# A hybrid decoder step: the single tokens' new recurrent state, made in quarters behind the delta rule

**Profile.** How to read it: one execution, slowest core, us unless ns; L and a number is a source line. 1 busy time by engine, 2 the same in 40 slices (tenths; PEclk the granted TensorE clock), 3 DMA queues, 4 the chain that set the end, 5 groups by cost and what they waited for, 6 DMA issues and landing times.

```text
span 958.9 us, 21255 instructions
## 1 busy us (share of the span) xinstructions
PE 931.3 (97%) x8658; PEld 877.0 (91%) x8658; DVE 514.8 (54%) x716; ACT 400.1 (42%) x694; POOL 237.0 (25%) x140
## 2 busy tenths in 40 slices
PE   6999999999997998999999999999999999999997
PEld 6999999998986776678899999999999999999997
DVE  5237598988887644332256657743443344334444
ACT  7435545556753455422222334422442145124433
POOL 2006975667779002000000004570000000000000
PEclk9999999999997999999999999999999999999999
DMA  8666696676686388679634942323333332253312
GB/s 251 175 229 209 206 305 191 194 221 194 202 261 195 100 253 275 217 239 294 198 89 133 284 119 82 107 79 102 89 88 89 98 98 88 88 150 113 94 37 89
DMA packets 184173, 156.50 MB, mean 163 GB/s; under 512 B 9217, under 2 KB 146123, under 8 KB 183702
## 3 DMA queue, kind: packets, MB, share of 16 engines
q1 hardware_dynamic: 165126, 141.33, 48.0%
q10 hardware_dynamic: 18968, 14.07, 4.8%
HBM read 146.51 MB, written 8.95 MB: 162 GB/s over the span
## 4 chain that ended last, share of the span: by engine, by line
PE 89%; DVE 4%; ACT 2%; POOL 2%; DMA 1%; issue 1%; SPq 1%; ACTq 0%; DVEq 0%
PE ps L462 72%; PE ps L2152 3%; PE ps L2161 3%; PE ps L2004 2%; PE ps L1823 2%; POOL ring L775 1%; PE ps L1971 1%; PE ps L2174 1%; PE ps L1994 1%; PE ps L2228 1%; DMA w_raw<-in_w_in 1%; PE ps L2181 1%; DVE lg L1277 1%; PE ps L1861 1%; DVE w_low L451 1%
## 5 line engine op out<-in xcount | busy, mean ns | idle before, releaser
L462 PE MATMUL ps<-xh,w_high 128*128 128x256 f32 x1216 | 256.8, 292 | 1.3 <-DVE w_low L451 0.9
L462 PE MATMUL ps<-xl,w_high 128*128 128x256 f32 x1216 | 245.4, 283 | 0.0
L462 PE MATMUL ps<-xh,w_low 128*128 128x256 f32 x1216 | 245.2, 283 | 0.0
L451 DVE TENSOR_TENSOR w_low<-w_raw,w_high 128x1024 fp32r<-128x1024 f32 x123 | 161.4, 1312 | 149.9 <-ACT w_high L446 149.6
L446 ACT ACTIVATE w_high<-w_raw 128x1024 fp32r<-128x1024 f32 x124 | 131.2, 1058 | 260.2 <-PE ps L462 258.8
L462 PEld LDWEIGHTS ps<-xh,w_high 128*128 128x128 f32 x1216 | 187.8, 189 | 17.9 <-issue 13.0
L462 PEld LDWEIGHTS ps<-xh,w_low 128*128 128x128 f32 x1216 | 189.1, 189 | 0.0
L462 PEld LDWEIGHTS ps<-xl,w_high 128*128 128x128 f32 x1216 | 189.0, 189 | 0.0
L775 POOL TENSOR_TENSOR ring<-ring,qb 128x1024 f32<-128x1024 f32 x64 | 153.0, 2414 | 109.0 <-DVE mtqk L1292 52.1
L462 PE MATMUL ps<-ml,w_high 128*128 128x256 f32 (+1 forms) x640 | 128.9, 283 | 0.0
L462 PE MATMUL ps<-mh,w_low 128*128 128x256 f32 (+1 forms) x640 | 128.9, 283 | 0.0
(11 more groups left out here) (378 smaller groups left out, 1117.6 us busy)
## 6 DMA issues: line engine op xcount, KB each, us to landing
ring<-in_cache_k SPq DMA_DIRECT2D x128, 256.0 KB, 3.2
ring<-in_cache_v SPq DMA_DIRECT2D x128, 256.0 KB, 3.5
w_raw<-in_w_in SPq DMA_DIRECT2D x66, 256.0 KB, 4.1
w_raw<-in_w_up SPq DMA_DIRECT2D x64, 256.0 KB, 3.1
w_raw<-in_w_down SPq DMA_DIRECT2D x64, 256.0 KB, 2.9
w_raw<-in_w_in ACTq DMA_DIRECT2D x24, 256.0 KB, 4.3
w_raw<-in_w_out SPq DMA_DIRECT2D x16, 256.0 KB, 3.3
ht_dram<-ht ACTq DMA_DIRECT2D x1, 2080.0 KB, 15.0
```

The lines of the kernel that those rows point to most:

```text
L451: dve.tensor_tensor(w_low[:, u % 2], w_raw[:, u % 4], w_high[:, u % 2].bitcast(F32), ALU.subtract).then_inc(S_lo, 1)
L462: last = pe.matmul(out[:, a:b], w[:, u % 2, k, :], x[:, i, a:b], start=(first + i == 0 and w is w_high and x is rhs_h), stop=(first + i == ...
```

**Starting point.**

- Time, median of 3: 960.09 us
- Profiled execution: span (no time apart from it is recorded): 958.9 us
- TensorE matmuls busy: 931.3 us (97%)
- VectorE, ScalarE, GpSimd busy: 514.8, 400.1, 237.0 us
- Chain that ended last, share of TensorE: 89%
- DMA moved: 156.5 MB, mean 163 GB/s

**Reference program.**

```python
def step(state, xs):                      # gated_delta_recurrent
    qt, kt, vt, gt, bt = xs
    state = state * jnp.exp(gt)[..., None, None]
    kv = jnp.einsum('bhd,bhde->bhe', kt, state)
    state = state + kt[..., :, None] * ((vt - kv) * bt[..., None])[..., None, :]
    return state, jnp.einsum('bhd,bhde->bhe', qt, state)
```

**Change tried.** The update is done in four quarters of two tokens each (8 head states, 512 KB of state and 512 KB of broadcast deltas). `dl` is written to DRAM before the value loads of the third token, laid out by quarters. Quarters 0 and 1 are loaded before the value loads of the eighth token, once the delta rule is through; each quarter is stored, and a later one loaded into its buffer, between the weight loads of the merge. The buffers move from the place of the output units' tiles to free space behind `mh` and `ml`; four MLP tiles move the other way. GpSimd starts each quarter when its loads have landed instead of at an MLP unit. The store goes out on SyncE's queue.

```diff
-        state = at("state", [P, NS * HA, DA], F32, r2)
-        dbc = at("dbc", [P, DA, NS * HA], F32, r2 + 16640)
+        state = at("state", [P, 2, 8, DA], F32, r1 + 33280)
+        dbc = at("dbc", [P, 2, DA, 8], F32, r1 + 41472)
...
+            def load_state(q):
+                sp.dma_start(state[:, q % 2], state_delta[0, 2 * q:2 * q + 2].rearrange("b h d e -> d (b h) e"))\
+                    .then_inc(sd_landed[q % 2], 16)
+                sp.dma_start(dbc[:, q % 2].rearrange("p e n -> p (e n)"),
+                             bc(quarters[q:q + 1].rearrange("o e n -> o (e n)"), [P, 8 * DA])).then_inc(sd_landed[q % 2], 16)
+            def store_state(q):
+                sp.wait_ge(S["sd_out"], 2 * q + 2)
+                sp.dma_start(sd_sample[0, 2 * q:2 * q + 2].rearrange("b h d e -> d (b h) e"), state[:, q % 2])\
+                    .then_inc(sd_stored, 16)
             for b in range(NS):
+                if b == 2:
+                    sp.wait_ge(*done("sm_dlt"))
+                    sp.wait_ge(qb_landed, 16)
+                    sp.wait_ge(qb_rest, 16)
+                    sp.dma_start(quarters.rearrange("q e n -> e q n"), dl[:].rearrange("p (q n) -> p q n", q=4)).then_inc(qb_kept, 16)
+                if b == 7:
+                    sp.wait_ge(S["s_out"], NCH)
+                    sp.wait_ge(qb_kept, 32)
+                    load_state(0)
+                    load_state(1)
                 for r in range(8):
                     value_group(b, r)
             for u in range(U_MERGE, U_MLP):
                 load_unit(sp, u)
-                if u == U_MERGE:
...
-                if u == U_OUT + 4:
-                    sp.wait_ge(unit_done, U_OUT)
-                    sp.wait_ge(qb_kept, 32)
-                    sp.dma_start(state[:], state_delta[0].rearrange("b h d e -> d (b h) e")).then_inc(st_landed, 16)
-                    sp.dma_start(dbc[:].rearrange("p e n -> p (e n)"),
-                                 bc(qb_dram.rearrange("(o b) c -> o (b c)", o=1), [P, NS * WB])).then_inc(st_landed, 16)
+                if u - U_MERGE in (1, 3):
+                    q = (u - U_MERGE) // 2
+                    store_state(q)
+                    sp.wait_ge(sd_stored, 16 + 16 * q + 16)
+                    load_state(q + 2)
+                if u - U_MERGE in (5, 7):
+                    store_state((u - U_MERGE) // 2)
...
-            g.wait_ge(unit_done, U_MLP + 2)
-            g.wait_ge(st_landed, 16 * 8)
             for i in range(8):
-                if i == 4:
-                    g.wait_ge(unit_done, U_MLP + 9)
+                q, half = divmod(i, 2)
+                if half == 0:
+                    g.wait_ge(sd_landed[q % 2], 16 + 32 * (q // 2 + 1))
...
-            act.wait_ge(S["sd_out"], 8)
-            act.dma_start(sd_sample[0].rearrange("b h d e -> d (b h) e"), state[:]).then_inc(stored, 16)
```

More of the change, by code:

```diff
@@ L342, in hybrid_step @@
         mx_ = at("mx_", [P, NT], F32, r1 + 57408)
[L343 to L346, removed]
+        sqh = at("sqh", [P, 2, NT], F32, r2)
+        ssum = at("ssum", [P, NT], F32, r2 + 4160)
+        rel = at("rel", [P, 2, NT], F32, r2 + 6240)
+        uu = at("uu", [P, 2, NT], F32, r2 + 10400)
         ys = at("ys", [NS, DM], F32, r1 + 61568)
@@ L373, in hybrid_step @@
         w_landed = [sem(f"w_landed{i}") for i in range(4)]
+        sd_landed, sd_stored = x_landed[2:4], x_landed[4]
         kv_landed = [sem(f"kv_landed{i}") for i in range(4)]
@@ L601, in value_group @@
                         .then_inc(kv_landed[r % 4], 16)
-            for b in range(NS):
+            quarters = qb_dram.rearrange("b c -> (b c)").rearrange("(q e n) -> q e n", q=4, e=DA)
+            def load_state(q):
[7 more added lines that the diff above has]
+                    .then_inc(sd_stored, 16)
+            for b in range(NS):
+                if b == 2:
[8 more added lines that the diff above has]
+                    load_state(1)
                 for r in range(8):
@@ L647, in _ @@
                     sp.dma_start(y_sample.rearrange("b s d -> (b s) d"), ys[:]).then_inc(stored, 16)
-            sp.wait_ge(stored, 16 * 10)
+            sp.wait_ge(stored, 16 * 9)
+            sp.wait_ge(sd_stored, 16 + 16 * 4)
             sp.wait_ge(stored_kv, 16 * 4)
@@ L807, in _ @@
                         g.tensor_tensor(k, k, wide(qks[:, c + 2, HA:]), ALU.mult).then_inc(S["k_scaled"], 1)
-            g.wait_ge(unit_done, U_MLP + 2)
-            g.wait_ge(st_landed, 16 * 8)
             for i in range(8):
-                if i == 4:
-                    g.wait_ge(unit_done, U_MLP + 9)
+                q, half = divmod(i, 2)
+                if half == 0:
+                    g.wait_ge(sd_landed[q % 2], 16 + 32 * (q // 2 + 1))
                 part = slice(4 * i, 4 * i + 4)
-                outer = dbc[:].rearrange("p e n -> p n e")[:, part]
-                g.tensor_tensor(state[:, part], state[:, part],
-                                bc(sbc[:, part].rearrange("p (n o) -> p n o", o=1), [P, HA, DA]), ALU.mult)
+                old, outer = (x[:, 4 * half:4 * half + 4] for x in (state[:, q % 2], dbc[:, q % 2].rearrange("p e n -> p n e")))
+                g.tensor_tensor(old, old, bc(sbc[:, part].rearrange("p (n o) -> p n o", o=1), [P, HA, DA]), ALU.mult)
                 link(g.tensor_tensor(outer, outer, bc(kq[:, part, 0:1], [P, HA, DA]), ALU.mult))
-                g.tensor_tensor(state[:, part], state[:, part], outer, ALU.add).then_inc(S["sd_out"], 1)
+                g.tensor_tensor(old, old, outer, ALU.add).then_inc(S["sd_out"], 1)
         @block.scalar
```

**Outcome.** Change in run time: +0.71%.

The changed kernel took 967.12 us (median of 4, 966.85 to 967.79) against 960.38 us for the kernel before (median of 4): a ratio of 1.0071, 95% interval 1.0057 to 1.0085, so 6.7 us slower. The profiled execution has a span of 964.9 us in place of 958.9, TensorE's matmuls are busy for 932.1 us in place of 931.3, and its mean granted clock is 0.991. Such averages over the whole kernel do not say where the time went; the waits and the windows of the stage do.

What follows compares the result with a forecast made beforehand. The prediction took TensorE as the bound, with at most 0.9 us to win. It added 0.4 us for the loads and 0.4 us for shared operands to 960.1, giving 960.9 us, range 959.2 to 964.0.

Steps and rivals of the forecast that it cites:

- The bound, and nothing to gain: From 420 to 760 us TensorE is the bound; taking the state update out of the MLP wins at most 0.9 us.
- The loads: Near 440 us, 2 MB queued before the last eight value groups causes no wait or about 1 us; charged 0.4 us.
- the strongest other outcome: Value loads slip in rounds 28 and 29, TensorE waits 3 us: 963.5 us; slower by over 0.2% had chance 0.30.
- The shared operands: In the merge, GpSimd's additions slow VectorE's three 0.7 us operations per unit to 6 us together; charged 0.4 us.
- few tenths of a microsecond per unit: In the merge, two or three units could each lose about 0.3 us to VectorE's slowed operations.

**Why the prediction was wrong.**

**The bound, and nothing to gain: right.** The step was that TensorE has no wait which taking the state update out of the MLP could remove. In both kernels TensorE runs the MLP without a wait, and from 420 us to the MLP the two old waits of 0.9 us together are unchanged.

**The loads: no wait, and at most 1 to 2 us.** The step charged 0.4 us for 2 MB of loads (state and deltas) ahead of the last value groups, and named as the strongest other outcome that the value loads slip and TensorE waits 3 us. That did not happen. The profiled execution shows no wait of TensorE for a value page between 420 us and the MLP, with the DMA engines at 1.07 and 0.94 where they had been at 0.82 and 0.67. With all transfers in the new place and GpSimd's instructions cut to 1/64 the kernel took 961.61 us, 1.1 us above before by the medians and 1.7 by the ratio (0.18%, 0.07 to 0.29%); the trace of that run has the same 102.6 us from the last small turn of the values to the MLP as the kernel before, and where its 1 to 2 us more lie stays open.

**The shared operands: the step that failed.** The prediction knew that VectorE slows down while GpSimd works, applied it to the merge's three operations per unit as a factor, and charged 0.4 us. It missed a chain of nine small VectorE operations (0.2 us each) that stands between the last values and the first merge unit, which TensorE may not start before the chain ends. In the kernel before, the chain ended 0.4 us ahead of that unit's start. GpSimd's third quarter landed exactly on it: its first instruction started 0.6 us behind the chain's first. And it is no factor: a held operation ended 0.04 to 0.08 us behind the GpSimd instruction that it met. Five of the nine took 0.86 to 1.42 us, the chain took 7.0 us instead of 2.4, and TensorE stood for 4.1 us.

**The clock: left out.** Behind that wait TensorE's granted clock was 0.50, the lower of its two levels (1.2 GHz of 2.4), and 36 matmuls took 6.95 us where 4.3 are usual. No term of the sum had this. The 24 matmuls of the unit's first product took 5.35 us from start to start in place of 2.88, so 2.5 us of the 6.7 are the clock's. The Trainium skill ("TensorE: Matmul & The Clock Gate", section "Part 1: The HAM clock gate") says that an idle TensorE falls to half rate. The traces agree for the waits of 4.1 and 5.6 us; behind one of 3.0 us the clock stayed at 1.00, and behind one of 1.8 us it fell, so the length of the wait alone does not decide.

**The main cause, as measured.** GpSimd's update of the third quarter, moved to 481 to 490 us, blocks VectorE's small operations that the first merge unit waits for: 4.1 us of wait and 2.5 us of lower clock are 6.6 of the 6.7 us of the result. With that quarter held back until the small operations were done, and all else as changed, the kernel took 962.88 us, 0.23% over before (0.05 to 0.40%). With only six GpSimd instructions of these shapes added to the kernel before at that point, and no transfer, it took 968.25 us, 0.71% over before, as much as the change. When TensorE did the merge's first product before waiting, the wait was 3.0 us, the clock stayed at 1.00, and the stretch from the chain's start to the MLP cost 3.65 us in place of 6.72, though the whole time fell only to 965.9 us.

**What the merge costs.** The prediction's few tenths of a microsecond per unit there were of the right kind: with the quarter held back, two quarters met the merge and TensorE waited once, 1.3 us, for `w_low`, which took 2.48 us in place of 1.22. In the changed kernel itself the merge had no such wait. But of the three 0.7 us operations that the prediction slowed together, the two that read PSUM stayed at 0.70 us beside GpSimd; only the third, with both inputs in SBUF, grew, to 1.5 and 2.0 us with the quarter held back.

**What to carry to other kernels.**

Work moved to an idle GpSimd costs nothing only where VectorE's operations beside it are not waited for. Before moving it, list VectorE's short dependent chains in the new place, above all at the seam between two stages: each small operation there can pay up to a whole GpSimd instruction (here up to 1.7 us for 0.2). Where the work must go there, a wait that starts it behind the chain (one here, which took 5.0 of the 6.7 us off the stretch and 4.2 off the whole time) comes first, and a wait of TensorE is to be priced with the clock that may fall behind it.

**What the hardware showed that was not expected.**

- A VectorE copy with one SBUF input (128x32, 0.18 us) was held like operations with two: 0.86 us in the changed kernel, and 1.45 to 1.46 us in three of the other kernels. Operations with one input in PSUM (128x520) were not: 0.70 us with and without GpSimd.
- The holding goes both ways: GpSimd's 128x512 addition took 1.5 to 1.6 us beside VectorE's small operations, and up to 2.5 us beside the merge's large ones.
- The chain's length depends on how the two engines meet: 7.0 us where GpSimd started 0.6 us behind the chain's first copy, and 8.5 to 9.0 us where it started 0.05 to 0.3 us behind it.
- The clock did not go by the wait's length alone. Behind waits of 4.1 and 5.6 us it was 0.50; behind one of 3.0 us, following full work and half a merge unit, it stayed at 1.00; behind one of 1.8 us, following 36 more matmuls, it fell only when TensorE had been working again for over 1 us, and averaged 0.59 from 492 to 496 us. What does decide was not found.
